# Re-ordering the hand-over from a batched stage to a tile-by-tile loop in a hybrid decoder layer

## The edit

Tile 4's h is transposed by TensorE (inside the gMLP stage, between ag1(0) and au0(1)) rather than by a DMA. The loads of post_g and of the first two tiles of x for the residual wait for the second half of w_out instead of the first. The last spatial and gate blocks of tile 3 come ahead of output(0), and the outputs 0 to 3 are placed among the blocks of tile 4, which leaves the common loop. In the gMLP stage VectorE takes the statistics of tile t ahead of the gate sum of tile t-1. Tile 4's decay terms get other buffers. The other engines' orders follow.

```diff
@@ -65,9 +65,13 @@
         uses += [("kv0", t), ("kv1", t)]
     uses += [("av0", 0), ("av1", 0), ("au0", 0), ("boT", G - 1), ("au1", 0)]
     for t in range(1, G):
-        uses += [("av0", t), ("av1", t), ("sp0", t - 1), ("sp1", t - 1), ("ag0", t - 1), ("ag1", t - 1), ("au0", t), ("au1", t)]
-    uses += [("sp0", G - 1), ("sp1", G - 1), ("ag0", G - 1), ("ag1", G - 1), ("lr", G), ("gl", G)]
-    for t in range(G, ntiles):
+        uses += [("av0", t), ("av1", t), ("sp0", t - 1), ("sp1", t - 1), ("ag0", t - 1), ("ag1", t - 1)]
+        uses += [("hT", G)] if t == 1 else []
+        uses += [("au0", t), ("au1", t)]
+    uses += [("lr", G), ("v0", G), ("sp0", G - 1), ("sp1", G - 1), ("ag0", G - 1), ("ag1", G - 1), ("gl", G)]
+    uses += [("v1", G), ("av0", G), ("av1", G), ("q", G), ("k", G), ("au0", G), ("au1", G), ("lr", G + 1)]
+    uses += [("sc", G), ("sp0", G), ("sp1", G), ("bg0", G), ("bg1", G), ("kv0", G), ("kv1", G), ("ag0", G), ("ag1", G), ("gl", G + 1)]
+    for t in range(G + 1, ntiles):
         more = t + 1 < ntiles
         uses += [("v0", t), ("v1", t), ("av0", t), ("av1", t)]
         uses += [("q", t), ("k", t), ("au0", t), ("au1", t)]
@@ -169,9 +173,9 @@
     kd_ = [half(wreg, 6144 + 256 * t, 512) if t < G else kd[:, :] for t in range(ntiles)]
     qfT_ = [heads(half(wreg, 7168 + 128 * t, 256) if t < G else qfT[:, :]) for t in range(ntiles)]
     odd = lambda t: t < G and t % 2 == 1
-    Eq_ = [heads(t2[:, 0:768] if odd(t) else edk[:, 0:768]) for t in range(ntiles)]
-    Ek_ = [heads(sgB[:, :] if odd(t) else edk[:, 768:1792]) for t in range(ntiles)]
-    dc_ = [heads(usg[:, 0:1280] if odd(t) else edk[:, 1792:3072]) for t in range(ntiles)]
+    Eq_ = [heads(usg[:, 1280:2048] if t == G else t2[:, 0:768] if odd(t) else edk[:, 0:768]) for t in range(ntiles)]
+    Ek_ = [heads(sgB[:, :] if t == G or odd(t) else edk[:, 768:1792]) for t in range(ntiles)]
+    dc_ = [heads(usg[:, 0:1280] if t == G or odd(t) else edk[:, 1792:3072]) for t in range(ntiles)]
     groups = lambda a: a.rearrange("p (g t) -> p g t", g=8)
     boT_ = [groups(half(edk, 512 * t, 1024)) if t < G - 1 else boT[:, :, :] for t in range(ntiles)]
     aoT_ = [groups(half(edk, 1536 + 512 * t, 1024)) if t < G - 1 else aoT[:, :, :] for t in range(ntiles)]
@@ -289,32 +293,38 @@
         sy.dma_start(out=flat(Qsb), in_=b_s.partition_broadcast(128)).then_inc(ld_bs, 16)
         sy.wait_ge(s_Q, 2)
         load_xn(G)
-        sy.wait_ge(ld_wo[0], 16)
+        sy.wait_ge(ld_wo[1], 16)
         sy.dma_start(out=pgB[:, :], in_=post_g.partition_broadcast(128)).then_inc(ld_pgB, 16)
         for t in range(NX):
             load_xr(t)
-
-        sy.wait_ge(s_sgT, 2)
-        sy.wait_ge(s_hb, G + 1)
-        sy.dma_start_transpose(out=hTs[0][:, :, :], in_=hb[:, :]).then_inc(ld_hT, 16)
         load_xn(G + 1)
-        for t in range(2):
+
+        def transpose_hb(t):
+            sy.wait_ge(s_hb, t + 1)
+            sy.dma_start_transpose(out=hTs[t % G][:, :, :], in_=hb[:, :]).then_inc(ld_hT, 16)
+
+        def transpose_kd(t):
+            sy.wait_ge(s_kdT, t + 1)
+            sy.dma_start_transpose(out=kd[:, :].rearrange("p (h d) -> p h d", h=4), in_=flat(kdT)).then_inc(ld_kd, 16)
+
+        store(0)
+        load_xr(2)
+        transpose_hb(G + 1)
+        load_xn(G + 2)
+        store(1)
+        load_xr(3)
+        transpose_kd(G)
+        for t in (2, 3):
             store(t)
-            load_xr(t + NX)
-        for t in range(G, ntiles):
-            if t > G:
-                sy.wait_ge(s_bo, t)
-                sy.dma_start_transpose(out=boT_[t - 1], in_=bo[:, :]).then_inc(ld_boT, 16)
+            load_xr(t + 2)
+        for t in range(G + 1, ntiles):
+            sy.wait_ge(s_bo, t)
+            sy.dma_start_transpose(out=boT_[t - 1], in_=bo[:, :]).then_inc(ld_boT, 16)
             if t + 1 < ntiles:
-                sy.wait_ge(s_hb, t + 2)
-                sy.dma_start_transpose(out=hTs[(t + 1) % G][:, :, :], in_=hb[:, :]).then_inc(ld_hT, 16)
+                transpose_hb(t + 1)
             if t + 2 < ntiles:
                 load_xn(t + 2)
-            if t == G:
-                store(2)
-                load_xr(4)
-            sy.wait_ge(s_kdT, t + 1)
-            sy.dma_start_transpose(out=kd[:, :].rearrange("p (h d) -> p h d", h=4), in_=flat(kdT)).then_inc(ld_kd, 16)
+            transpose_kd(t)
             store(t - 1)
             if t + 1 < ntiles:
                 load_xr(t + 1)
@@ -528,22 +538,41 @@
             spatial(t - 1)
             by_feature("ag0", t - 1)
             by_feature("ag1", t - 1)
+            if t == 1:
+                transposed_h(G)
             by_feature("au0", t)
             by_feature("au1", t)
-        output(0)
+        low_rank(G)
+        by_token("v0", G)
         spatial(G - 1)
         by_feature("ag0", G - 1)
         by_feature("ag1", G - 1)
-        low_rank(G)
+        output(0)
+        gate(G)
+        by_token("v1", G)
+        by_token("av0", G)
         output(1)
-        gate(G)
-
-        for t in range(G, ntiles):
+        by_token("av1", G)
+        by_feature("q", G)
+        output(2)
+        by_feature("k", G)
+        by_feature("au0", G)
+        output(3)
+        by_feature("au1", G)
+        low_rank(G + 1)
+        keys_and_scores(G)
+        spatial(G)
+        by_token("bg0", G)
+        by_token("bg1", G)
+        attend(G)
+        by_feature("ag0", G)
+        by_feature("ag1", G)
+        gate(G + 1)
+
+        for t in range(G + 1, ntiles):
             more = t + 1 < ntiles
             by_token("v0", t)
             by_token("v1", t)
-            if t == G:
-                output(2)
             by_token("av0", t)
             by_token("av1", t)
             output(t - 1)
@@ -646,7 +675,7 @@
         def square_y(t):
             se.wait_ge(s_y, t + 1)
             if t < G:
-                se.wait_ge(s_u1, 3 if t == 0 else 4)
+                se.wait_ge(s_u1, G)
                 if t > 0:
                     se.wait_ge(s_out, t)
             se.activation(out=t2[:, :], in_=po[:, :], func=AF.Square, accum_out=stat[:, 32:33]).then_inc(s_ssy, 1)
@@ -698,6 +727,7 @@
             silu_b(t)
             square_o(t)
         gelu_v(0)
+        square_x(G)
         norm_v(0)
         gelu_u(0)
         for t in range(1, G):
@@ -705,22 +735,33 @@
             silu_a(t - 1)
             norm_v(t)
             gelu_u(t)
-            if t == 1:
-                square_x(G)
+        copy_lr(G)
+        copy_v(0, G)
+        silu_a(G - 1)
         square_y(0)
-        silu_a(G - 1)
-        copy_lr(G)
+        log_decay(G)
+        copy_v(1, G)
+        square_x(G + 1)
+        decays_q(G)
+        decays_k(G)
         square_y(1)
-        log_decay(G)
-
-        for t in range(G, ntiles):
+        gelu_v(G)
+        norm_v(G)
+        square_y(2)
+        gelu_u(G)
+        square_y(3)
+        copy_lr(G + 1)
+        silu_b(G)
+        square_o(G)
+        silu_a(G)
+        log_decay(G + 1)
+
+        for t in range(G + 1, ntiles):
             more = t + 1 < ntiles
             copy_v(0, t)
             copy_v(1, t)
             if more:
                 square_x(t + 1)
-            if t == G:
-                square_y(2)
             decays_q(t)
             decays_k(t)
             gelu_v(t)
@@ -749,10 +790,10 @@
             ve.tensor_scalar(out=hb_[t][:, :], in0=xn_[t], scalar1=stx[:, t % 4, 2:3], scalar2=None, op0=ALU.mult).then_inc(s_hb, 1)
 
         def take_hT(t):
-            if t < G:
+            if t <= G:
                 ptb = filled(ve, "hT", t)[:, :].bitcast(BF16).rearrange("p (c t) -> p c t", c=8)
             else:
-                ve.wait_ge(ld_hT, 16 * (t - G + 1))
+                ve.wait_ge(ld_hT, 16 * (t - G))
                 ptb = hTs[t % G][:, :, :]
             ve.tensor_tensor(out=hTs[t % G][:, :, :], in0=ptb, in1=gt[:, :].unsqueeze(2).to_broadcast([128, 8, 128]), op=ALU.mult).then_inc(s_hT, 1)
 
@@ -900,31 +941,43 @@
             normed_o(t)
         take_boT(G - 1)
         stats_v(0)
+        mean_x(G)
         ve.wait_ge(ld_lng, 16)
         for t in range(1, G):
+            if t == 1:
+                scale_x(G)
+            stats_v(t)
             gate_sum(t - 1, 0)
-            stats_v(t)
-            if t == 2:
-                mean_x(G)
-                scale_x(G)
+            if t == 1:
                 take_hT(G)
+        gate_sum(G - 1, 0)
         ve.wait_ge(ld_pgB, 16)
         mean_y(0)
         normed_y(0)
-        gate_sum(G - 1, 1)
+        sum_decays(G)
+        mean_x(G + 1)
+        scale_x(G + 1)
         mean_y(1)
         normed_y(1)
-
-        for t in range(G, ntiles):
+        stats_v(G)
+        take_q(G)
+        take_hT(G + 1)
+        mean_y(2)
+        normed_y(2)
+        take_k(G)
+        mean_y(3)
+        normed_y(3)
+        take_scores(G)
+        gate_sum(G, G)
+        update_state(G)
+        normed_o(G)
+
+        for t in range(G + 1, ntiles):
             more = t + 1 < ntiles
             sum_decays(t)
```

(35 more changed lines are left out.)

## What the kernel has to compute

```python
def hybrid_layer(x, pre_g, w_in, w_a2, b_a2, a_ln_g, a_ln_b, a_w_s, a_b_s, b_norm_g, w_out, post_g):
    h = rmsnorm(x, pre_g)                         # x: (8, 2048, 1024) float32
    z = jnp.einsum('bsd,de->bse', h, w_in)        # 1024 -> 6160
    a_u, a_v, a_gate, b_q, b_k, b_v, b_gate, b_lr = jnp.split(z, cuts, axis=-1)
    a_out = chunked_sgu(gelu(a_u), gelu(a_v), a_ln_g, a_ln_b, a_w_s, a_b_s) * silu(a_gate)   # gMLP, chunks of 128
    gate_logit = b_lr @ w_a2 + b_a2
    log_a = log_sigmoid(gate_logit) / 16
    o = gla_chunked(b_q, b_k, b_v, log_a)         # gated linear attention, 4 heads, carried state
    b_out = rmsnorm(o, b_norm_g) * silu(b_gate)
    y = jnp.einsum('bse,ed->bsd', jnp.concatenate([a_out, b_out], -1), w_out)   # 2048 -> 1024
    return x + rmsnorm(y, post_g)
```

## The kernel as it stood

| | us |
|---|---|
| median of 3 runs | 555.75 (554.84 to 557.04) |
| profiled execution, span of the slowest core | 552.5 (cores 549.4 to 552.5) |
| PE busy | 507.6 (92%) |
| DVE busy | 293.7 (53%) |
| ACT busy | 289.8 (52%) |
| POOL busy | 257.8 (47%) |
| chain that ended last: PE, DVE, DMA, issue, ACT, POOL | 78%, 6%, 5%, 4%, 3%, 3% |

### Profiler output for the unedited kernel

How to read it: one execution, slowest core, us unless ns; L and a number is a source line. 1 busy time by engine, 2 the same in 40 slices (tenths; PEclk the granted TensorE clock), 3 DMA queues, 4 the chain that set the end, 5 groups by cost and what they waited for, 6 DMA issues and landing times.

```text
span 552.5 us, 13452 instructions; the slowest of 8 cores (549.4 to 552.5 us)
## 1 busy us (share of the span) xinstructions
PE 507.6 (92%) x5092; PEld 342.9 (62%) x5092; DVE 293.7 (53%) x570; ACT 289.8 (52%) x565; POOL 257.8 (47%) x269
## 2 busy tenths in 40 slices
PE   1698889996899899999999999999999999999983
PEld 1286456883645567676584857676675848576751
DVE  4487475624332645646474745656474737556343
ACT  2374444760543465756556564657565574646540
POOL 5394342432355363545446363625555462735351
PEclk9899999999799899999999999999999999999998
DMA  8999999995022423323323223323224223213011
GB/s 162 201 165 192 177 179 178 167 184 120 39 99 38 161 59 68 96 59 97 69 87 48 78 59 69 95 63 103 59 87 73 85 46 88 59 30 96 1 50 38
DMA packets 43823, 52.82 MB, mean 96 GB/s; under 512 B 32688, under 2 KB 32816, under 8 KB 43760
## 3 DMA queue, kind: packets, MB, share of 16 engines
q1 hardware_dynamic: 38304, 33.31, 22.9%
q0 software_dynamic: 4896, 18.38, 20.2%
q10 hardware_dynamic: 560, 0.27, 0.3%
HBM read 52.77 MB, written 8.39 MB: 111 GB/s over the span
## 4 chain that ended last, share of the span: by engine, by line
PE 78%; DVE 6%; DMA 5%; issue 4%; ACT 3%; POOL 3%; DVEq 0%; ACTq 0%; POOLq 0%; SPq 0%
PE pb L356 26%; PE pb L345 26%; PE po L455 18%; DMA wreg<-x 3%; DMA hT<-hb 2%; PE pb L402 2%; PE po L416 1%; PE po L419 1%; PE pb L430 1%; DVE bo L799 1%; PE pb L391 1%; DVE t L833 1%; PE pb L471 1%; PE pb L466 1%; ACT wreg L581 1%
## 5 line engine op out<-in xcount | busy, mean ns | idle before, releaser
L1008 POOL TENSOR_TENSOR usg<-usg,t 128x1024 f32<-128x1024 f32 x16 | 37.7, 2358 | 61.3 <-DVE t L833 61.3
L345 PE MATMUL pb<-wi_v,hT 128*128 128x512 bf16 x256 | 61.5, 393 | 2.7 <-DMA wi_v<-w_in 2.7
L356 PE MATMUL pb<-hT,wi_ag 128*128 128x128 bf16 x1024 | 61.8, 222 | 0.0
L356 PEld LDWEIGHTS pb<-hT,wi_ag 128*128 128x128 bf16 x1024 | 60.4, 100 | 0.3
L356 PE MATMUL pb<-hT,wi_au 128*128 128x128 bf16 x1024 | 60.0, 219 | 0.0
L345 PE MATMUL pb<-wi_bg,hT 128*128 128x512 bf16 x256 | 59.1, 385 | 0.0
L356 PEld LDWEIGHTS pb<-hT,wi_au 128*128 128x128 bf16 x1024 | 57.9, 98 | 0.2
L345 PE MATMUL pb<-wi_av,hT 128*128 128x512 bf16 x256 | 57.9, 379 | 0.0
L985 POOL TENSOR_TENSOR edk<-cs 128x256 f32<-128x256 f32 (+1 forms) x48 | 43.9, 944 | 24.4 <-DVE cs L762 24.4
L1022 POOL TENSOR_TENSOR xr<-xr,t 128x1024 f32<-128x1024 f32 x15 | 35.2, 2347 | 40.2 <-DVE t L843 40.2
L619 ACT ACTIVATE bo<-vg,stat 128x1024 bf16<-128x1024 f32 x16 | 19.9, 1241 | 58.4 <-DVE stat L821 58.4
(11 more groups left out here) (166 smaller groups left out, 929.7 us busy)
## 6 DMA issues: line engine op xcount, KB each, us to landing
xr<-x SPq DMA_DIRECT2D x16, 512.0 KB, 4.1
out<-xr SPq DMA_DIRECT2D x15, 512.0 KB, 2.9
xn<-x SPq DMA_DIRECT2D x12, 512.0 KB, 5.3
wreg<-w_out POOLq DMA_DIRECT2D x2, 2048.0 KB, 32.0
wi_v<-w_in POOLq DMA_DIRECT2D x2, 1024.0 KB, 20.5
wi_bg<-w_in POOLq DMA_DIRECT2D x2, 1024.0 KB, 32.6
wi_av<-w_in POOLq DMA_DIRECT2D x2, 1024.0 KB, 40.3
wi_au<-w_in POOLq DMA_DIRECT2D x2, 1024.0 KB, 49.1
```

What stands on the lines that cost most here:

```text
L345: ins = te.matmul(pt[:, :], lhsT=hT[:, c, :], rhs=wi[what][:, c, :], start=(c == 0), stop=(c == 7))
L356: ins = te.matmul(pt[:, j * 128:(j + 1) * 128], lhsT=wi[what][:, c, j * 128:(j + 1) * 128], rhs=hT[:, c, :], start=(c == 0), stop=(c == 7))
L1008: ge.tensor_tensor(out=uT[:, :, :], in0=uT[:, :, :], in1=t1, op=ALU.mult).then_inc(s_u1, 1)
```

## A guess before measuring

TensorE was taken to bound the kernel around the change. Gross 8.1 + 2.6 + 3.7 = 14.4 us, less 0.6, 1.5, 0.4 and 0.5, gave 11.4 us net, so 544.3 us, between 540.5 and 549.0.

## Timing with the edit

Run time stayed within half a per cent, down by 0.43%.

The changed kernel took 553.86 us (median of 7 runs, 552.76 to 554.58) where the kernel before took 555.77 us beside it: ratio 0.9957, interval 0.9942 to 0.9972. It is faster by 0.4%, 1.9 us; 11.4 us were forecast. Measured once more later, on another occasion, it took 552.52 us, ratio 0.9985 (0.9973 to 0.9997).

The account below looks back on a forecast made before the run.

Parts of the forecast that it names:

- 11.4 us were forecast: Whole kernel: net gain after 14.4 us gross less 0.6, 1.5, 0.4 and 0.5 us, giving 544.3 us.
- the 8.07 us wait ahead of the last spatial matmuls: TensorE ahead of spatial(3): taking the transposing DMA off VectorE's path removes this 8.07 us wait.
- 8.1 + 2.1 + 0.4 - 0.6 = 10.0 us: Forecast terms: 8.1 us wait, 2.1 us gate-matmul clock, 0.4 us spatial clock, less 0.6 us for eight TensorE transposes.
- tile 4's 2.59 us wait ahead of the scores: TensorE ahead of tile 4's first scores: spreading its blocks, so output(3) ends earlier than just before take_k(4), removes 2.59 us.
- about 0.4 was forecast: At the outputs: each waits for the one before to be read, three times about 0.4 us, two there before.
- 0.5 was forecast: Tile 4's gate block: some 0.5 us lost at ag0(4), whose bank waits for gate_sum(4).
- about 1.5 us of waiting: Ahead of ag0(3): stats_v(3) before gate_sum(2) delays gated_u(2), gated_a(2) and gelu_u(3), costing about 1.5 us.
- the clock would hold: TensorE after the removed stops: full clock returns 2.1 + 1.2 us on gate and bg matmuls, 0.4 us on spatial.
- w_out, post_g and x could come late: Risk at output(0) or its read: late loads stop TensorE over 12 us, clock falls, time about 560 us.
- From 185 us on it never stops: Reading of the trace before: TensorE runs without stopping from 185 us, with the loss in the stage before.
- the 14.4 us forecast as saved: Gross saving on TensorE's path: 8.1 us and 2.6 us of waits plus 3.7 us of slow clock.

## Looking back

### Why the prediction was wrong

The main cause: in the gMLP stage of tiles 0 to 3 the change lets VectorE take the layer-norm statistics of tile t ahead of the gate sum of tile t-1, and that closes a loop that none of TensorE's work is in. GELU of u(t) must wait until GpSimd has multiplied u(t-1) away; GELU of v(t+1) stands behind it on ScalarE; the statistics of tile t+1 wait for that, the gate sum of tile t for the statistics, and GpSimd's two products, 2.35 us each, for the gate sum; then comes u(t+1). A round took 13.09 us, and TensorE's work for it 11.05 us. TensorE waited 1.13, 1.88 and 3.28 us ahead of the gate blocks of tiles 1, 2 and 3, and ran part of the last at the slow clock (5.36 us for what takes 3.73 us). With the old order of these steps put back alone, in an otherwise changed kernel, it took 545.82 us instead of 552.5 to 553.9 us.

Point by point:

- That the 8.07 us wait ahead of the last spatial matmuls would go, once no transposing DMA holds VectorE: right. With TensorE's transposes alone in the kernel before, it took 545.32 us, 1.4% or 7.9 us less (ratio 0.9857). The size was too large: 8.1 + 2.1 + 0.4 - 0.6 = 10.0 us were counted, from the one profiled core with the longest wait, while over the eight cores it was 5.3 to 8.1 us.
- That tile 4's 2.59 us wait ahead of the scores would go: right in itself, but not as a gain. The spread outputs brought 1.40 us ahead of output(2), where about 0.4 was forecast, and 0.96 + 1.10 us in tile 4's attention and gate block, where 0.5 was forecast. The kernel with the old gMLP order and everything else moved (545.82 us) isn't faster than the one with the transposes alone (545.32 us).
- "gated_u(2) and gated_a(2) ... end near 129.7 us, and gelu_u(3) waits for them; ag0(3) needs its bank, about 1.5 us of waiting": this is the step that failed. The link was right, but it was counted as one delay in the last tile. gelu_u(3) is followed back to gelu_u(2) by the same links, and gelu_u(2) to gelu_u(1), so in every round TensorE waits for what the loop takes longer than its own work: 6.29 us in three waits instead of 1.5 us in one. The last is the longest as TensorE's own work in that round is only 13.08 - 3.28 = 9.80 us. With the statistics first in the kernel that has only the transposes, the two earlier waits alone, 1.12 + 1.87 us, made it 3.1 us slower.
- That the clock would hold: missed for one block. TensorE stood 3.28 us, and its next 64 matmuls took 5.20 us from the block's start to the next block's, 81 ns each, against 3.57 us, 55.8 ns each, for the gate block of tile 0. The granted clock was 1.00 in their first microsecond, 0.50 (the 1.2 GHz level) from 141 to 143 us, and 1.00 (2.4 GHz) from 144 us on. The price isn't fixed: on core 2 the same block ran in 3.73 us after a wait of 3.27 us, on core 4 in 6.42 us. The Trainium skill, "TensorE: Matmul & The Clock Gate", section "Wait — 56ns, not 53.3ns?", gives start-to-start times of 106.7 ns at 1.2 GHz and 55.6 ns at 2.4 GHz for matmuls of 128 columns; the full-speed block here agrees, and the 81 ns lie between, as part of the block ran at either level.
- That w_out, post_g and x could come late: they didn't. The first output waited for none of them.
- Two readings of the trace before were loose, without effect on the outcome. "From 185 us on it never stops": the 2.59 us stop ended at 186.49 us, and TensorE waited again in the last tile (1.9 and 1.5 us). And 64 matmuls of 128 columns take 3.73 us at the full clock; 3.62 us is the time of 16 of 512 columns.

With the sizes measured on the profiled cores the sum comes out near the result. Of the 14.4 us forecast as saved, 1.6 us of clock didn't return; off that go 0.6 us of transposes, 6.3 us for the loop, 1.2 us for the outputs (1.91 us of waits instead of 0.69) and 2.1 us in tile 4's attention and gate block: 14.4 - 1.6 - 0.6 - 6.3 - 1.2 - 2.1 = 2.6 us. From the first spatial matmul to the end the profiled core took 456.7 us before and 453.7 us after, 3.0 us less; by the medians it was 1.9 us, and under 1 us when measured once more (ratio 0.9985). As the gain from the 8.07 us wait was counted about 2 us too large for the time of the slowest core, the sum is good to about 2 us and not better.

A table load stands in each round of the loop. The Trainium skill, "ScalarE: Activation LUTs", section "What ACT_TABLE_LOAD costs", gives about 1283 ns for the load itself, and this trace shows 1.28 us each time. It starts when GpSimd's product ends and not while ScalarE idles ahead of it (5.50 us), so it belongs to the loop in full: without it a round would be 13.09 - 1.28 = 11.8 us, an estimate, still over TensorE's 11.05 us.

Turning ScalarE's order instead, with the statistics left first, gave 549.26 us beside the changed kernel's 552.52 us. That opened the loop through GpSimd, as GELU of v no longer waited for it, but made one of 12.19 us between TensorE and ScalarE. What stays open is how much of the 1.9 us gain the later loads of post_g and x carry; they weren't tried alone.

### What to carry to other kernels

When two steps of neighbouring tiles change places on an engine, follow the new waits round until they come back to the same step of the next tile, and compare that round with the busiest engine's work for a tile. A delay that is found once and has such a round behind it is paid in every tile, by as much as the round is longer than that work. A wait that is to go is best read on every core, since the slowest core after the change need not be the one before. And measure a bundle's parts alone: here one part gave all of the gain, one gave nothing, and one took most of it back.

### What the runs showed of the hardware that was not expected

A tiny VectorE instruction, 128x1, took fourteen times as long while GpSimd multiplied. With the gate sum first, the last step of the statistics falls into gated_a; with the statistics first it doesn't. In the run with the old gMLP order, the timelines of DVE and POOL show:

```profile
103.67 2.23 DVE L862 SCALAR_TENSOR_TENSOR stat<-stat 128x1 f32<-128x1 f32 x1 [1.34 <-POOL stat L1050]
```

```profile
103.54 2.35 POOL L1064 TENSOR_TENSOR edk<-usg 128x1024 bf16<-128x1024 f32 x1
```

and in the changed kernel DVE:

```profile
103.19 0.16 DVE L862 SCALAR_TENSOR_TENSOR stat<-stat 128x1 f32<-128x1 f32 x1 [0.79 <-POOL stat L1050]
```

The long one ends at 105.90 us, with GpSimd's instruction (105.89 us). The Trainium skill, "GPSIMD Engine Reference", section "1. Specifications", says that GpSimd's interfaces to SBUF are shared with VectorE and contended by VectorE instructions with two SBUF inputs; this instruction reads its tensors from SBUF, and its 2.23 us against 0.16 us agree. The statistics' instructions with one input took 0.68 us each beside GpSimd's first product, as they do without it. The order with the statistics first does away with this delay of 2.07 us in each of three tiles, and was still the slower one. With the gate sum first the delay was hidden behind TensorE's work in the first two rounds. In the third it was not: there the chain that ended last ahead of tile 3's gate block, TensorE's wait of 1.13 us, runs through it, as DVE and ACT of the same run show.

```profile
126.37 2.24 DVE L862 SCALAR_TENSOR_TENSOR stat<-stat 128x1 f32<-128x1 f32 x1 [1.35 <-POOL stat L1050]
```

```profile
128.70 1.24 ACT L648 ACTIVATE bo<-vg,stat 128x1024 bf16<-128x1024 f32 x1 [3.23 <-DVE stat L862]
129.96 1.28 ACT L655 ACT_TABLE_LOAD   x1
```

GELU of u(3) follows this table load. No run took the delay away and kept the gate sum first, so what that would give isn't known.
